# A decoder layer with 64 routed experts: the shared expert's up products moved behind the fourth and seventh pair of experts, and VectorE's chain before the first gather reordered

## The chip, the cores and the metric

One core of one Trainium2 chip runs the whole layer. The metric is the device time of one execution in microseconds, the median of three runs.

## The reference

One layer works on 256 tokens of width 1024, all in float32. Two token mixers (a gated delta rule and a causal attention) come first and add onto `h`. The part that the change touches is the mixture of experts behind them:

```python
hn = rms_norm(h, norm_ffn)                      # 256 x 1024
scores = sigmoid(hn @ w_router)                 # 64 experts
idx = top_k(scores + router_bias, 8)            # 8 of 64 per token
gates = scores of those 8 / their sum * 2.5
for e in range(64):                             # every expert: 1024 -> 256 -> 1024
    routed += (silu(hn @ we_gate[e]) * (hn @ we_up[e]) * gates[:, e]) @ we_down[e]
shared = (silu(hn @ ws_gate) * (hn @ ws_up)) @ ws_down
h = h + routed + shared
h = h + sigmoid(rms_norm(h) @ w_ple_gate) * rms_norm(p @ w_ple)
```

## The kernel before

Each engine has a program of its own, written out by hand, and they meet at counting semaphores. Nothing is scheduled automatically: the order on an engine is the order in the source. TensorE's results go to eight PSUM banks. `bank_fills` lists which bank each early product gets, and `wait_drained(engine, name)` waits until that bank has been read out.

The mixers take the first 400 us. Then the token rows are normed (`hn`) and transposed into `actT`; the router's products (L1339, L1374) give the scores; VectorE picks the top eight (L2071 to L2074), TensorE counts each token's rank within its expert by two products (L1382, L1383), and VectorE turns the ranks into positions (`posx`).

Experts are worked off two at a time, in 32 pairs. Up to 32 tokens of each expert are gathered by one-hot products with `hparts` (L1402), which holds the token rows as three bf16 parts whose sum is the float32 row (`rest_of_parts`, L2057 to L2061). Half of the gathered block is copied to `xg` by ScalarE (L888), half by VectorE (L2129, L2148). A pair is then, on TensorE:

- gate and up products from `xg` (L1445, 64 products in 128 records)
- `add_parts` of the pair before (L1415): its result `y`, split into three bf16 parts by VectorE (L2167 to L2173), is added to the rows of `h` that stand in banks 0 to 3. The first pair has nothing before it and adds a zeroed `y` by `add_whole` (L1423)
- two transposes of the hidden block (L1462), the gather for the next pair (L1402), the one-hot block's own transpose and gates (`places`, L1407, L1408)
- the down products (L1475)

`triples` runs three pairs in a hardware loop over three slots of weights in SBUF. SyncE's queue loads 6.3 MB per pair in three transfers of 2 MB, each issued once TensorE has read the old contents: gate (L514), up (L517) and down (L524). The first three pairs' weights are loaded before the loop, wherever their place in `arena` comes free.

The shared expert is computed beside the routing: `shared` (L1346) makes its gate and up products, 16 + 16 matmuls of 128x256, in banks `sh.0` and `sh.1`. All of them stand before the first pair. `open_rows` (L1354) opens the four banks into which ScalarE then places `h` (L875). The shared down products (L1365) stand behind the seventh and the thirteenth pair. In both kernels every engine reads `passes` into a register once (`value_load`, a TENSOR_LOAD): it tells whether an expert has over 32 tokens.

Of the kernel before, what the change touches and what calls it, by code (L numbers as in the profile page):

```python
# [5 lines left out]
P = 128  # L6
# [65 lines left out]
def bank_fills():  # L72
# [40 lines left out]
    f += ["e.1.1", "routerT", "router", "sh.0", "rank", "sh.1"]  # L113
    return g + [(name, LAST_BANKS) for name in f]
# [14 lines left out]
def program(nc, x, p, norm_mix, w_in, conv_w, a_log, dt_bias, gdn_norm, fox_f_bias, q_norm, k_norm,  # L129
# [3 lines left out]
    with ctx:  # L133
# [12 lines left out]
        ones = sb("ones", [P, P])  # L146
        tri = sb("tri", [P, P])
        stri = sb("stri", [P, P])
        negm = sb("negm", [P, P])
# [100 lines left out]
        spread = [spare[:, P // 2 * i:P // 2 * (i + 1)].bitcast(BF16) for i in range(SLOTS)]  # L250
        spread_last = spare[:, 256:256 + P]
        yparts = spare[:, 512:2048].bitcast(BF16).rearrange("p (k d) -> p k d", k=3)
# [3 lines left out]
        suw = at(D0 + EW, EW).rearrange("p (c f) -> p c f", c=KC)  # L256
        sdw = h[:, :, :].rearrange("p n c -> p (n c)").rearrange("p (c d) -> p c d", c=2)
        shid = [at(B0 + 5120, 256), wsm[:, :, :].rearrange("p c n -> p (c n)")]
        ssil = [at(B0 + 7168 + 256 * i, 256) for i in range(2)]
        shidT = [wrt[:, 4 * i:4 * i + 4, :].rearrange("p a b -> p (a b)").rearrange("p (c t) -> p c t", c=2) for i in range(2)]  # L260
# [63 lines left out]
        sgw_loaded, suw_loaded, sgw_read, ngain_loaded = (sem(q) for q in ("sgw_loaded", "suw_loaded", "sgw_read", "ngain_loaded"))  # L324
# [3 lines left out]
        gu_silu = sem("gu_silu")  # L328
        hidT_filled, hidT_ready = sem("hidT_filled"), sem("hidT_ready")
# [69 lines left out]
        rinv_x = [stats(NT) for _ in range(3)]  # L399
        u_s = stats(64).rearrange("p (n c) -> p n c", n=NT)  # L400
# [11 lines left out]
        gbT = stats(256)  # L412
        qk_ss = stats(32).rearrange("p (n c) -> p n c", n=NT)
# [27 lines left out]
        def _(sp):  # L441
# [108 lines left out]
            for n in range(NT):  # L550
                for j in range(2):
                    wait_drained(sp, f"e.{n}.{j}")
            sp.dma_start(suw, ws_up[0].rearrange("(q c) f -> q c f", c=KC)).then_inc(suw_loaded, 16)
# [4 lines left out]
            wait_filled(sp, "sh.0")  # L558
            wait_filled(sp, "sh.1")
            sp.wait_ge(parts_ready, NT)  # L560
            load_down(0, slice(0, 2))

            with sp.Fori(0, PAIRS // SLOTS - 1) as k:
                for s in range(SLOTS):
                    load_pair(s, bass.ds(k * 6 + (6 + 2 * s), 2), k * SLOTS + (s + 1))
# [102 lines left out]
        def _(act):  # L668
# [208 lines left out]
            place_rows(0)  # L877
            def shared_silu(n):
                wait_filled(act, f"sh.{n}")
                a.activation(ssil[n], ps(f"sh.{n}")[:, 0:DE], ACT.Silu).then_inc(gu_silu, 1)  # L880

            def shared_columns(n):
                act.wait_ge(hidT_filled, n + 1)
                a.activation(shidT[n], bank[6 + n][:, 0:DE].rearrange("p (c t) -> p c t", c=2), ACT.Copy).then_inc(hidT_ready, 1)
# [5 lines left out]
            shared_silu(0)  # L890
            place_rows(1)
            shared_columns(0)
            shared_silu(1)
            gathered(1)
            shared_columns(1)
            act.wait_ge(passes_ready, 1)
            np_act = act.value_load(passes[0:1, 0:1], min_val=1, max_val=P // CAP)
# [11 lines left out]
            def experts(r):  # L909
                with act.Fori(0, PAIRS - 1) as k:  # L910
# [6 lines left out]
            experts(0)  # L917
            def finish(r):
                for n in range(NT):
                    act.wait_ge(added, r * PAIRS + (2 * n + 2))  # L920
                    a.activation(hsum[:, n, WT:D], bank[2 * n + 1][:, :], ACT.Copy).then_inc(hsum_right, 1)
# [21 lines left out]
        def _(pe):  # L943
# [398 lines left out]
            pe.wait_ge(sgw_loaded, 16)  # L1342
            def shared(n, w, lo, chunks=range(KC)):
                o = ps(f"sh.{n}")
                for c in chunks:
                    ins = t.matmul(o[:, lo:lo + DE], actT[:, c, n * P:n * P + P], w[:, c, :], start=(c == 0), stop=(c == KC - 1))  # L1346
                return ins

            def open_rows(n, *held):

                pe.wait_ge(first_parts, 1)
                for j in range(2):
                    wait_drained(pe, held[j])
                    t.matmul(bank[2 * n + j][:, :], identb[:, :], hparts[:, 0, 0, 0:WT], start=True, stop=True).then_inc(rows_opened, 1)  # L1354

            def shared_columns(n):
                for c in range(2):
                    ins = t.transpose(bank[6 + n][:, c * P:c * P + P], shid[n][:, c * P:c * P + P], ident[:, :])
                ins.then_inc(hidT_filled, 1)

            def shared_down(n):
                pe.wait_ge(hidT_ready, n + 1)
# [5 lines left out]
            o = open_bank("router")  # L1368
            open_bank("sh.0")
            shared(0, sgw, 0, range(0, 2))  # L1370
            wait_drained(pe, "routerT")
            pe.wait_ge(folds_made, 2)
            for n in range(NT):
                ins = t.matmul(o[:, NE * n:NE * n + NE], routerT[:, n * P:n * P + P], fold64[:, :], start=True, stop=True)  # L1374
            close(ins, "router")
            shared(0, sgw, 0, range(2, KC))
            open_rows(0, "routerT", "router")
            open_bank("sh.1")
            shared(1, sgw, 0, range(0, 4))
# [4 lines left out]
            shared(1, sgw, 0, range(4, KC)).then_inc(sgw_read, 1)  # L1384
            pe.wait_ge(suw_loaded, 16)
            close(shared(0, suw, DE), "sh.0")
            shared(1, suw, DE, range(0, 4))
            for b in range(8):
                if b not in (place["rank"][0], place["sh.1"][0]):
                    pe.wait_ge(drained[b], opened[b])  # L1390
            open_rows(1, "sh.0", "rank")
            shared_columns(0)
            close(shared(1, suw, DE, range(4, KC)), "sh.1")
# [16 lines left out]
            def add_parts(s):  # L1410
                for j in range(2):
                    for k in range(3):
                        for n in range(NT):
                            hp = slice(2 * CAP * n, 2 * CAP * n + 2 * CAP)
                            ins = t.matmul(bank[2 * n + j][:, :], spread[s][hp, :], yparts[hp, k, WT * j:WT * j + WT],  # L1415
# [12 lines left out]
            wait_drained(pe, "rank")  # L1428
            pe.wait_ge(hidT_ready, 1)
            gather(1)  # L1430
            pe.wait_ge(gparts_ready, 1)
            places(slice(0, 2))
            pe.wait_ge(passes_ready, 1)
            np_pe = pe.value_load(passes[0:1, 0:1], min_val=1, max_val=P // CAP)
            def pair(s, prev, before, turn, e2, splits, columns=None):
# [3 lines left out]
                pe.wait_ge(y_ready[0], before + 1)  # L1439
# [8 lines left out]
                pe.wait_ge(y_ready[1], before + 1)  # L1448
                pe.wait_ge(place_ready, before + 1)
                if columns is not None:  # L1450
                    columns(1)
                if prev is None:
                    pe.wait_ge(last_spread, splits + 1)
# [5 lines left out]
                if columns is not None:  # L1459
                    pe.wait_ge(hidT_ready, 2)  # L1460
# [3 lines left out]
                if e2 is not None:  # L1464
                    gather(before + 2)
                pe.wait_ge(phidT_ready, before + 1)
                if e2 is not None:
                    places(e2)
                pe.wait_ge(d_loaded[s], turn * 16)
# [9 lines left out]
            def triples(r, lo, hi):  # L1479
                with pe.Fori(lo, hi) as k:  # L1480
                    for i in range(1, SLOTS + 1):
                        s = i % SLOTS
                        pair(s, i - 1, r * PAIRS + k * SLOTS + i, r * TURNS[s] + k + (2 if s == 0 else 1), bass.ds(k * 6 + (2 * i + 2), 2),
                             r * (PAIRS - 1) + k * SLOTS + i)

            def first_pair(r, columns=None):
                pair(0, None, r * PAIRS, r * TURNS[0] + 1, slice(2, 4), r, columns)
# [4 lines left out]
            wait_drained(pe, "sh.1")  # L1492
            pe.wait_ge(h_placed, 2 * NT)
            first_pair(0, shared_columns)
            triples(0, 0, 2)
            pe.wait_ge(sdw_loaded, 16)
            shared_down(0)
            triples(0, 2, 4)
            shared_down(1)
            triples(0, 4, PAIRS // SLOTS)  # L1500
            last_pair(0)
            def finish(r):
                last = r * PAIRS
                pe.wait_ge(y_ready[0], last + 1)
                pe.wait_ge(y_ready[1], last + 1)
                pe.wait_ge(last_spread, r + 1)
# [44 lines left out]
            with pe.Else():  # L1551
                with pe.Fori(1, np_pe) as r:
                    pe.wait_ge(y_ready[1], r * PAIRS + 1)
# [10 lines left out]
        def _(dve):  # L1564
# [487 lines left out]
            def rest_of_parts(n):  # L2052
# [4 lines left out]
                seq(v.tensor_tensor(hn[:, n, :], hn[:, n, :], hparts[:, 0, n, :], ALU.subtract))  # L2057
                seq(v.tensor_copy(hparts[:, 1, n, :], hn[:, n, :]))
                if n == 1:
                    shared_hidden(0)  # L2060
                v.tensor_tensor(hparts[:, 2, n, :], hn[:, n, :], hparts[:, 1, n, :], ALU.subtract).then_inc(parts_ready, 1)  # L2061

            rest_of_parts(0)
            embedding(1, 1)
            wait_drained(dve, "e.1.1")
            for j in range(2):
                v.memset(y[:, WT * j:WT * j + WT], 0.0).then_inc(y_ready[j], 1)
# [11 lines left out]
            dve.wait_ge(onehot_ready, 1)  # L2079
            for n in range(NT):  # L2080
                seq(v.tensor_tensor(gates[:, n, :], chosen[:, n, :], sg[:, n, :], ALU.mult))
                seq(v.tensor_reduce(gsum[:, n, 0:1], gates[:, n, :], AX.X, ALU.add))
# [203 lines left out]
```

## Time and profile before

| | before |
|---|---|
| median of 3 runs | 911.04 us (910.19 to 911.14) |
| the profiled execution's own time | 912.24 us |
| its span, first to last instruction | 910.5 us |
| TensorE busy | 894.6 us (98%) |
| VectorE busy | 498.6 us (55%) |
| ScalarE busy | 197.3 us (22%) |
| mean granted TensorE clock | 0.999 of full speed |
| moved by DMA | 266.26 MB, mean 292 GB/s |

The span counts from the first to the last instruction; the own time has 1.7 us more around it. Shares are averages over the whole run, and stages differ. PE is TensorE, DVE VectorE, ACT ScalarE, SP SyncE.

### The profile page before, as it was taken

Reading aid. Unit: us, or ns where it says so; the run is one execution under the profiler, and the core shown is the slowest. Engines: PE = TensorE matmul, PEld = TensorE weight load, DVE = VectorE, ACT = ScalarE, POOL = GpSimd, SP = SyncE. Lnnn points to the kernel's source line nnn. Section 1 sums busy time; section 2 is a strip of 40 time slices with the busy share of each in tenths; the row PEclk is TensorE's granted clock in tenths of the full one; section 3 lists DMA queues with packets and bytes.
Section 4 is the critical chain, followed back from the end, with each engine's and each line's share of the span. In section 5 each row is a group of like instructions: output and inputs, shape, how many; then the busy total and the mean of one; then the engine's idle time right before and its main releaser. Section 6 shows DMA issues by size and latency. Waiting matters only on the chain.

```text
span 910.5 us, 21048 instructions
## 1 busy us (share of the span) xinstructions
PE 894.6 (98%) x9202; PEld 512.3 (56%) x9202; DVE 498.6 (55%) x927; ACT 197.3 (22%) x397; POOL 46.1 (5%) x72
## 2 busy tenths in 40 slices
PE   8999999999999999999999999999999999999987
PEld 7888745455745454457555555545555555555443
DVE  3656726954586886965445344443444444444457
ACT  2214200021426651242111101111111111111122
POOL 4011100050110000020000000000000000000000
PEclk9999999999999999999999999999999999999999
DMA  8543425563151438967999999999999999999951
GB/s 262 208 154 117 160 93 167 163 203 112 74 175 47 149 114 347 361 265 278 395 420 421 421 421 418 421 423 420 418 423 422 421 422 422 423 421 421 422 226 49
DMA packets 65020, 266.26 MB, mean 292 GB/s; under 512 B 11289, under 2 KB 13962, under 8 KB 40010
## 3 DMA queue, kind: packets, MB, share of 16 engines
q1 hardware_dynamic: 64954, 265.54, 74.0%
q8 instruction: 38, 0.62, 0.3%
q14 instruction: 12, 0.10, 0.0%
q10 hardware_dynamic: 16, 0.00, 0.0%
HBM read 263.69 MB, written 1.84 MB: 292 GB/s over the span
## 4 chain that ended last, share of the span: by engine, by line
PE 82%; SPq 9%; DMA 4%; DVE 2%; ACT 1%; issue 1%; POOL 0%; DVEq 0%; ACTq 0%; POOLq 0%
PE bank L1445 18%; PE bank L982 15%; PE bank L1475 9%; PE bank L1091 9%; PE bank L972 9%; PE bank L1402 4%; DMA arena<-in_we_down 4%; PE bank L1415 3%; SPq L517 3%; SPq L514 3%; SPq L524 3%; PE bank L1524 2%; PE bank L959 2%; PE bank L1045 2%; PE bank L1346 2%; PE bank L1462 1%
## 5 line engine op out<-in xcount | busy, mean ns | idle before, releaser
L1445 PE MATMUL bank<-arena 128*32 128x256 f32 x4096 | 227.8, 379 | 4.0 <-DMA arena<-in_we_up 3.0
L1445 PEld LDWEIGHTS bank<-arena 128*32 128x32 f32 x4096 | 133.2, 110 | 105.8 <-issue 18.8
L1475 PE MATMUL bank<-arena 128*32 128x512 f32 x1024 | 116.5, 595 | 0.7 <-DMA arena<-in_we_down 0.7
L982 PE MATMUL bank<-arena 128*128 128x512 f32 x248 | 111.1, 598 | 0.0
L1091 PE MATMUL bank<-actT,arena 128*128 128x256 f32 x384 | 85.6, 381 | 0.0
L972 PE MATMUL bank<-arena,actT 128*128 128x512 f32 x192 | 83.5, 593 | 0.0
L1091 PEld LDWEIGHTS bank<-actT,arena 128*128 128x128 f32 x384 | 72.2, 191 | 10.2 <-issue 0.8
L982 PEld LDWEIGHTS bank<-arena 128*128 128x128 f32 x248 | 45.8, 190 | 53.9 <-issue 53.8
L2143 DVE SCALAR_TENSOR_TENSOR arena<-arena,gslot,bank 128x256 f32<-128x256 f32 x32 | 15.4, 480 | 100.0 <-ACT arena L901 100.0
L687 ACT ACTIVATE arena<-bank 128x512 f32<-128x512 f32 (+2 forms) x69 | 35.5, 534 | 154.7 <-PE bank L972 82.7
L901 ACT ACTIVATE arena<-bank 128x256 f32<-128x256 f32 x32 | 12.3, 384 | 260.7 <-PE bank L1445 260.2
L2158 DVE COPY arena<-bank 128x512 f32<-128x512 f32 x32 | 22.1, 691 | 80.9 <-PE bank L1475 80.9
L1475 PEld LDWEIGHTS bank<-arena 128*32 128x32 f32 x1024 | 30.2, 109 | 59.9 <-issue 57.3
L972 PEld LDWEIGHTS bank<-arena,actT 128*128 128x128 f32 x192 | 36.0, 190 | 43.2 <-issue 43.0
L2148 DVE COPY arena<-bank 128x512 f32<-128x512 f32 x31 | 21.4, 692 | 69.3 <-PE bank L1402 69.3
L1402 PE MATMUL bank<-onehot,arena 128*128 128x64 bf16 x1536 | 50.0, 193 | 0.0
L1402 PEld LDWEIGHTS bank<-onehot,arena 128*128 128x128 bf16 x1536 | 49.2, 98 | 0.5
L1415 PE MATMUL bank<-actT 64*128 64x512 bf16 x372 | 45.5, 378 | 0.0
L2169 DVE TENSOR_TENSOR arena<-arena,actT 128x1024 f32<-128x1024 f32 x31 | 38.0, 1225 | 1.1
L2173 DVE TENSOR_TENSOR actT<-arena,actT 128x1024 bf16<-128x1024 f32 x31 | 38.0, 1225 | 1.1
L959 PE MATMUL bank<-ident,arena 128*128 128x128 f32 (+1 forms) x206 | 29.4, 286 | 4.1 <-DMA arena<-in_norm_mix 2.4
L907 ACT ACTIVATE arena<-bank 128x512 f32<-128x512 f32 x32 | 19.1, 597 | 65.8 <-PE bank L1475 65.8
(322 smaller groups left out, 918.7 us busy)
## 6 DMA issues: line engine op xcount, KB each, us to landing
arena<-in_we_gate SPq DMA_DIRECT2D x32, 2048.0 KB, 22.3
arena<-in_we_up SPq DMA_DIRECT2D x32, 2048.0 KB, 24.2
arena<-in_we_down SPq DMA_DIRECT2D x32, 2048.0 KB, 22.3
arena<-in_w_in SPq DMA_DIRECT2D x17, 2048.0 KB, 8.4
arena<-in_w_branch_gdn SPq DMA_DIRECT2D x2, 2048.0 KB, 7.9
arena<-in_w_branch_fox SPq DMA_DIRECT2D x2, 2048.0 KB, 8.4
arena<-in_w_out SPq DMA_DIRECT2D x2, 2048.0 KB, 10.2
arena<-in_w_ple_gate SPq DMA_DIRECT2D x2, 2048.0 KB, 33.1
```

What stands on the lines that cost most here:

```text
L514: sp.dma_start(gu_in[s][:, 0], we_gate[0, pick].rearrange("e (q c) f -> q e (c f)", c=KC)).then_inc(gate_loaded[s], 16)
L687: a.activation(dst, ps(name)[:, 0:cols_used] if len(dst.shape) == 2 else ps(name)[:, 0:cols_used].rearrange("p (a b) -> p a b", a=dst.shap ...
L959: ins = t.transpose(o[0:w, i * P:i * P + rows_in], v, ident[0:rows_in, 0:rows_in])
L972: ins = t.matmul(o[:, :], lhs[:, c, n * P:n * P + P], w[:, c, :], start=(c == 0), stop=(c == KC - 1))
L982: ins = t.matmul(o[:, :], lhs[:, c, :], rhs[:, c, :], start=fresh and c == 0, stop=c == HC - 1, skip_group_check=not fresh)
L1091: ins = t.matmul(o[:, i * S:i * S + S], w[:, c, col:col + P], actT[:, c, :], start=(c == 0), stop=(c == KC - 1))
L1402: ins = t.matmul(bank[5 + half][:, c * P + n * 2 * CAP:c * P + (n + 1) * 2 * CAP], hparts[:, k, n, (4 * half + c) * P:(4 * half + c + 1) * P],
L1415: ins = t.matmul(bank[2 * n + j][:, :], spread[s][hp, :], yparts[hp, k, WT * j:WT * j + WT], start=False, stop=False, skip_group_check=True)
L1445: ins = t.matmul(bank[4][i * CAP:i * CAP + CAP, m * DE:m * DE + DE], xg[:, c, i * CAP:i * CAP + CAP], gu_in[s][:, m, i % 2, c * DE:c * DE ...
L1475: ins = t.matmul(bank[4 + j][i * CAP:i * CAP + CAP, :], hidT[:, c, i * CAP:i * CAP + CAP], d_in[s][:, i % 2, c * D + WT * j:c * D + WT * j ...
L2169: v.tensor_tensor(y, y, yparts[:, 0, :], ALU.subtract).then_inc(y_rest, 1)
L2173: v.tensor_tensor(yparts[:, 2, :], y, yparts[:, 1, :], ALU.subtract).then_inc(y_split, 1)
```

## The change

Eight edits, made together:

1. The shared up products leave the stretch before the first pair. They go to bank 6, eight of them before the fourth looped pair and eight before the seventh (pairs are counted from 0 in the following, so before pairs 4 and 7). The gate products of both token tiles share one bank (`sg`).
2. `parts`, `shid` and the transposes follow: VectorE multiplies the shared hidden block behind pairs 3 and 6, TensorE transposes it before pair 13, and the shared down products stand before pairs 19 and 25 (before: 7 and 13).
3. The first pair no longer adds. In it the gather for pair 1 stands where `add_whole` stood, so ahead of the transposes.
4. VectorE's chain: top eight, positions, one-hot, last bf16 part, and only then the gates, the first half of `xg`'s copy, the gates' parts and the count of passes. The two memsets of `y` are gone.
5. The bf16 parts of `y` go from `actT` to `masks` (the four constant masks, made one tensor), `wrt`, a piece of `arena` and `wsm`, so that `actT` lives on for the late up products. The third part is now two instructions of 512 columns.
6. SyncE's queue: the first pair's down weights come in two halves, `ws_up` goes into `h`, `ws_down` follows it there behind pair 6, and the loads of pairs 3 to 31 stand in the same order as before.
7. `value_load` moves: on TensorE from ahead of the first pair to between pairs 3 and 4, on ScalarE and VectorE behind the last pair.
8. `triples` is now entered six times (1, 1, 2, 2, 2 and 2 rounds of three pairs; before 2, 2 and 6).

```diff
-    f += ["e.1.1", "routerT", "router", "sh.0", "rank", "sh.1"]
+    return g + [("e.1.1", (1,)), ("routerT", (0,)), ("router", (2,)), ("sg", (7,)), ("rank", (4,))]
...
@@ SyncE
+            load_first_down(1, first_down_loaded)
+            sp.wait_ge(h_placed, 2 * NT)
             sp.dma_start(suw, ws_up[0]...).then_inc(suw_loaded, 16)
-            sp.wait_ge(sgw_read, 1)
+            sp.wait_ge(parts_ready, NT)
+            load_first_down(0, d_loaded[0])
+            sp.wait_ge(sgate_filled, NT)
             load_down(1, slice(2, 4))
-            sp.wait_ge(h_placed, 2 * NT)
+            load_pairs(0, 2)
+            load_pair(0, slice(18, 20), 7)
+            sp.wait_ge(sup_filled, NT)
             sp.dma_start(sdw, ws_down[0]...).then_inc(sdw_loaded, 16)
-            load_down(0, slice(0, 2))
...
@@ TensorE, pair
+                    if m == 0 and opening:
+                        pe.wait_ge(gu_silu, NT)
+                        pe.wait_ge(gparts_ready, 1)
+                        places(slice(0, 2))
...
+                if opening:
+                    gather(2)
+                elif prev is None:
...
@@ TensorE, order of the pairs
-            first_pair(0, shared_columns)
-            triples(0, 0, 2)
+            first_pair(0, True)
+            pe.wait_ge(h_placed, 2 * NT)
+            triples(0, 0, 1)
+            pe.wait_ge(passes_ready, 1)
+            np_pe = pe.value_load(passes[0:1, 0:1], min_val=1, max_val=P // CAP)
+            pe.wait_ge(suw_loaded, 16)
+            pe.wait_ge(xb_ready, SLOTS + 2)
+            shared_up(0)
+            triples(0, 1, 2, (shid_made, 1))
+            pe.wait_ge(xb_ready, 2 * SLOTS + 2)
+            shared_up(1)
+            triples(0, 2, 4, (shid_made, 2))
+            pe.wait_ge(xb_ready, 4 * SLOTS + 2)
+            for n in range(NT):
+                shared_columns(n)
+            triples(0, 4, 6, (hidT_ready, NT))
             pe.wait_ge(sdw_loaded, 16)
             shared_down(0)
-            triples(0, 2, 4)
+            triples(0, 6, 8)
             shared_down(1)
-            triples(0, 4, PAIRS // SLOTS)
+            triples(0, 8, PAIRS // SLOTS)
...
@@ VectorE, pair
                 output(before)
+                if shared is not None:
+                    shared_hidden(shared)
```

On TensorE, between the rank products and the first pair, the kernel before has these rows (`bank<-arena,actT 128x256` are shared products, `bank<-onehot,arena` the gather, `bank<-arena 32x256` a pair's gate and up products):

```order
L1383 MATMUL bank<-stat,ones 128x128
L1346 MATMUL bank<-arena,actT 128x256 x4
L1346 MATMUL bank<-arena,actT 128x256 [waits suw_loaded]
L1346 MATMUL bank<-arena,actT 128x256 x11
L1354 MATMUL bank<-arena,identb 128x512 [waits drained6,drained7,drained5,first_parts,drained2,drained1,drained0]
L1354 MATMUL bank<-arena,identb 128x512 [waits drained3]
L1358 MATMUL bank<-ident,arena 128x128 x2
L1346 MATMUL bank<-arena,actT 128x256 x4
L1402 MATMUL bank<-onehot,arena 128x64 [waits hidT_ready,onehot_ready,drained3,parts_ready]
L1402 MATMUL bank<-onehot,arena 128x64 x47
L1407 MATMUL bank<-identb,onehot 128x128 [waits gparts_ready]
L1408 MATMUL bank<-gparts,onehot 128x12
```

The changed kernel has these there:

```order
L1405 MATMUL bank<-stat,masks 128x128
L1364 MATMUL bank<-arena,actT 128x256 x7
L1418 MATMUL bank<-onehot,arena 128x64 [waits parts_ready,onehot_ready,drained6,drained5]
L1418 MATMUL bank<-onehot,arena 128x64 x47
L1364 MATMUL bank<-arena,actT 128x256 x2
L1459 MATMUL bank<-arena 32x256 [waits xb_ready,drained4,xa_ready,gate_loaded0]
L1459 MATMUL bank<-arena 32x256 x31
L1423 MATMUL bank<-identb,onehot 128x128 [waits gparts_ready,gu_silu]
L1424 MATMUL bank<-gparts,onehot 128x12
L1459 MATMUL bank<-arena 32x256 [waits up_loaded0]
L1459 MATMUL bank<-arena 32x256 x31
L1418 MATMUL bank<-onehot,arena 128x64 [waits onehot_ready,place_ready]
```

Twenty shared products stood between rank and gather or first pair; nine stand there now, seven of them ahead of the gather. `places` has moved into the first pair.

Between pair 3 and pair 4 the changed TensorE program has (the kernel before goes from one pair's down products straight to the next pair's gate products):

```order
L1496 MATMUL bank<-arena 32x512 [waits xa_ready]
L1496 MATMUL bank<-arena 32x512 x7
L1501 REGISTER_ALU
L1501 COMPARE_AND_BRANCH
L1517 TENSOR_LOAD passes [waits passes_ready]
L1517 ISA x2
L1376 MATMUL bank<-h,actT 128x256 [waits xb_ready,suw_loaded]
L1376 MATMUL bank<-h,actT 128x256 x7
L1501 UNCONDITIONAL_BRANCH
L1459 MATMUL bank<-arena 32x256 [waits xb_ready,y0_ready,xa_ready,gate_loaded1]
```

The register load and eight up products now stand in the middle of the stream of pairs.

On VectorE the changed kernel has these rows from the second token tile's top eight to the copy that lets the first pair begin (`posx` positions, `onehot` the one-hot block, `gsum` the gates' sums, `arena<-bank 128x512` the copy of half of `xg`):

```order
L2109 TENSOR_TENSOR stat<-stat,wsm 128x64 [waits dve_step]
L2093 CAST arena<-arena 128x1024
L2118 TENSOR_SCALAR posx<-bank 128x2x64 [waits filled4,dve_step]
L2119 TENSOR_TENSOR posx<-posx,stat 128x2x64 [waits dve_step]
L2120 TENSOR_SCALAR posx<-posx 128x2x64 [waits dve_step]
L2121 TENSOR_SCALAR posx<-posx 128x2x4 [waits dve_step]
L2124 TENSOR_TENSOR onehot<-iota,posx 128x128 [waits dve_step]
L2096 TENSOR_TENSOR arena<-arena 128x1024
L2129 TENSOR_TENSOR stat<-stat,wsm 128x64
```

Before, the gates' eight instructions stood ahead of the positions, and the passes, the gates' parts and the three splits of the second tile stood between positions and gather. Seven more instructions of the gates, the ranks' maximum and the copy follow behind the last row shown.

## Rows read from the trace of the kernel before

**Rows 1.** The page: GB/s in 40 slices of the span, 22.8 us each
```profile
GB/s 262 208 154 117 160 93 167 163 203 112 74 175 47 149 114 347 361 265 278 395 420 421 421 421 418 421 423 420 418 423 422 421 422 422 423 421 421 422 226 49
```

**Rows 2.** Windows: stretch, its length, busy us of each engine, granted clock, DMA share, GB/s
```profile
412.50:416.50 4.00, 4.00 (x22) 3.59 (x21) 2.97 (x16) 1.03 (x1) 0.00 (x0) 1.00 0.26 33
422.00:452.00 30.00, 29.01 (x488) 17.48 (x490) 9.80 (x24) 4.81 (x11) 0.00 (x0) 1.00 0.96 369
...
470.00:820.00 350.00, 350.00 (x5616) 186.66 (x5612) 155.35 (x276) 49.08 (x100) 0.00 (x0) 1.00 1.01 421
```

**Rows 3.** TensorE in order of time, last pairs: start, length, instructions, wait before
```profile
817.74 7.30 PE L1445 MATMUL bank<-arena 128*32 128x256 f32 x128
...
861.50 3.64 PE L1445 MATMUL bank<-arena 128*32 128x256 f32 x64
866.12 3.66 PE L1445 MATMUL bank<-arena 128*32 128x256 f32 x64 [0.99 <-DMA arena<-in_we_up]
...
872.20 3.64 PE L1475 MATMUL bank<-arena 128*32 128x512 f32 x32 [0.65 <-DMA arena<-in_we_down]
```

**Rows 4.** The chain that ended last: start, length, what, before pairs 1 and 7
```profile
406.76 1.06 PE bank L1346 x4
...
413.46 6.91 PE bank L1346 x32
432.75 1.92 PE bank L1423 x8
...
440.15 6.91 PE bank L1445 x128
447.06 1.40 PE bank L1415 x12
448.46 0.37 PE bank L1462 x2
448.83 1.40 PE bank L1402 x48
...
450.29 3.57 PE bank L1475 x32
...
522.43 3.63 PE bank L1365 x8
526.06 7.04 PE bank L1445 x128
```

**Rows 5.** TensorE in order of time: the first pair's wait
```profile
425.27 7.11 PE L1445 MATMUL bank<-arena 128*32 128x256 f32 x128 [0.99 <-DVE arena L2129]
```

**Rows 6.** VectorE in order of time: chosen experts, gates, positions, parts, copy
```profile
410.76 0.23 DVE L2074 TENSOR_TENSOR stat<-stat,wsm 128x64 f32<-128x64 f32 x1
411.02 0.23 DVE L2081 TENSOR_TENSOR stat<-stat,wsm 128x64 f32<-128x64 f32 x1
...
413.57 0.29 DVE L2093 TENSOR_SCALAR posx<-bank 128x128 f32<-128x128 f32 x1 [0.58 <-PE bank L1383]
...
419.99 1.22 DVE L2061 TENSOR_TENSOR arena<-arena 128x1024 bf16<-128x1024 f32 x1
...
424.33 0.69 DVE L2129 COPY arena<-bank 128x512 f32<-128x512 f32 x1 [0.49 <-PE bank L1402]
```

**Rows 7.** SyncE in order of time: start of the issue, its length, what is loaded
```profile
421.84 0.34 SPq L557 DMA_DIRECT2D h<-in_ws_down  x1
...
838.78 4.61 SPq L524 DMA_DIRECT2D arena<-in_we_down  x1
```

**Rows 8.** L524 in the windows 453.9:454 and 838.7:838.8: issue to landing
```profile
DMA to landing us min/median/max: 12.4/12.4/12.4
...
DMA to landing us min/median/max: 33.3/33.3/33.3
```

**Rows 9.** ScalarE in order of time, behind its own register load
```profile
433.72 0.39 ACT L901 ACTIVATE arena<-bank 128x256 f32<-128x256 f32 x1 [0.55 <-issue]
```

**Rows 10.** The page's DMA queues: packets, MB, share of 16 engines' span
```profile
q8 instruction: 38, 0.62, 0.3%
```

More of the change, by code:

```diff
@@ L145, in program @@
         ident = sb("ident", [P, P])
[L146 to L149, printed above, removed]
+        masks = sb("masks", [P, 4 * P])
+        ones, tri, stri, negm = (masks[:, P * i:P * i + P] for i in range(4))
         nhalf = sb("nhalf", [P, 32])
@@ L328, in program @@
         gu_silu = sem("gu_silu")
+        sgate_filled, sup_filled, shid_made = (sem(q) for q in ("sgate_filled", "sup_filled", "shid_made"))
+        first_down_loaded = sem("first_down_loaded")
         hidT_filled, hidT_ready = sem("hidT_filled"), sem("hidT_ready")
@@ L907, in output, with experts @@
                 a.activation(y[:, 0:WT], bank[4][:, :], ACT.Copy).then_inc(y_ready[0], 1)
-            def experts(r):
-                with act.Fori(0, PAIRS - 1) as k:
+            def experts(r, opening=False):
+                if opening:
+                    with act.Fori(0, 4 * SLOTS + 1) as k:
+                        hidden(k + 1)
+                        gathered(k + 2)
+                        output(k + 1)
+                    for n in range(NT):
+                        shared_columns(n)
+                with act.Fori(4 * SLOTS + 1 if opening else 0, PAIRS - 1) as k:
                     hidden(r * PAIRS + k + 1)
@@ L1366, in shared_down @@
                                        start=False, stop=False, skip_group_check=True)
-            o = open_bank("router")
-            open_bank("sh.0")
-            shared(0, sgw, 0, range(0, 2))
+            pe.wait_ge(sgw_loaded, 16)
+            open_bank("sg")
+            shared_gate(0, range(0, 2))
             wait_drained(pe, "routerT")
             pe.wait_ge(folds_made, 2)
+            o = open_bank("router")
             for n in range(NT):
@@ L1375, in _ @@
             close(ins, "router")
[L1376 to L1379, printed above, removed]
+            shared_gate(0, range(2, 5))
+            open_rows()
+            shared_gate(0, range(5, 7))
             pe.wait_ge(onehot_ready, 1)
@@ L1383, in _ @@
             close(t.matmul(o[:, 2 * NE:4 * NE], ones[:, :], chosen[:, :, :], start=True, stop=True), "rank")
[L1384 to L1393, printed above, removed]
+            shared_gate(0, range(7, KC)).then_inc(sgate_filled, 1)
+            shared_gate(1, range(0, 6))
+            for b in (5, 6):
+                pe.wait_ge(drained[b], opened[b])
             def gather(t_):
@@ L1427, in _, with pair @@
             pe.wait_ge(parts_ready, NT)
-            wait_drained(pe, "rank")
-            pe.wait_ge(hidT_ready, 1)
             gather(1)
[L1431 to L1435, printed above, removed]
+            shared_gate(1, range(6, KC)).then_inc(sgate_filled, 1)
+            def pair(s, prev, before, turn, e2, splits, opening=False, free=None):
                 pe.wait_ge(gate_loaded[s], turn * 16)
@@ L1438, in pair @@
                 pe.wait_ge(xb_ready, before + 1)
-                pe.wait_ge(y_ready[0], before + 1)
+                if opening:
+                    wait_drained(pe, "rank")
+                else:
+                    pe.wait_ge(y_ready[0], before)
                 for m, done in enumerate((pgate_filled, pgu_filled)):
@@ L1447, in pair @@
                     ins.then_inc(done, 1)
-                pe.wait_ge(y_ready[1], before + 1)
+                    if m == 0 and opening:
+                        pe.wait_ge(gu_silu, NT)
+                        pe.wait_ge(gparts_ready, 1)
+                        places(slice(0, 2))
+                if not opening:
+                    pe.wait_ge(y_ready[1], before)
                 pe.wait_ge(place_ready, before + 1)
[L1450 to L1453, printed above, removed]
+                if opening:
+                    gather(2)
+                elif prev is None:
+                    pe.wait_ge(last_spread, splits)
                     add_whole()
@@ L1463, in pair @@
                 ins.then_inc(phidT_filled, 1)
-                if e2 is not None:
+                if e2 is not None and not opening:
+                    if free is not None:
+                        pe.wait_ge(*free)
                     gather(before + 2)
@@ L1477, in pair, with triples @@
                     ins.then_inc(y_filled[j], 1)
-            def triples(r, lo, hi):
+            def triples(r, lo, hi, free=None):
                 with pe.Fori(lo, hi) as k:
@@ L2158, in output, with pair @@
                 v.tensor_copy(y[:, WT:D], bank[5][:, :]).then_inc(y_ready[1], 1)
-            def pair(following, before, e2, splits):
+            def pair(following, before, e2, splits, shared=None):
                 hidden(before)
```

208 lines of the change are left out of this document (110 added, 98 removed).

## The prediction

> **What bounds the kernel now.** I read the page first. From slice 21 to slice 38 DMA moves 418 to 423 GB/s and never more [rows 1]; over 470 to 820 us TensorE is busy 350.0 of 350.0 us at the full granted clock while DMA stands at a share of 1.01 [rows 2]. So both are full through the pairs, and the question is which of them ends last.
>
> The chain of waits gives TensorE's price of a pair: 6.91 + 1.40 + 0.37 + 1.40 + 0.06 + 3.57 = 13.71 us, from the gate products at 440.15 to the next at 453.86 [rows 4]. A pair's weights are 6.29 MB, which at 421 GB/s take 14.94 us. DMA is thus 1.2 us slower per pair and lives on its lead of three loaded pairs. The landings show the lead being eaten: a down load lands 12.4 us after its issue at 453.9, and 33.3 us after it at 838.8 [rows 8].
>
> The end shows when it is gone. Pair 28 starts at 817.74; three unstalled pairs would start pair 31 at 858.87, and it starts at 861.50. Inside it TensorE waits for the up weights and then for the down weights, whose products begin at 872.20 [rows 3], just as that load lands (838.78 + 33.3 = 872.1) [rows 7, 8]. Unstalled they would begin at 858.87 + 6.91 + 1.40 + 0.37, plus 0.6 as an estimate for ScalarE's copy between transposes and down products, so at 868.1. The late weights therefore cost 4.1 us and all of it in the last three pairs; up to there TensorE's own work sets the time.
>
> The stretch before the first pair matters for both. DMA moves only 33 GB/s over 412.5 to 416.5 and 369 over 422 to 452 [rows 2]: the queue waits for TensorE to release the slots.
>
> **The change, part by part: TensorE up to pair 1.** Before, from the shared products' start at 406.76 to pair 1 at 440.15 it takes 33.4 us [rows 4].
> - The sixteen up products are 32 records, the price of the row of 32 shared records at 413.46: 6.91 us, removed here and paid back inside the stream [rows 4].
> - `add_whole` goes for good: 1.92 us [rows 4].
> - Four transposes of the shared hidden block move to pair 13: 0.6 us here (an estimate from 0.37 for two [rows 4]), and 0.6 again there.
> - What stays (gate products, router, opened rows, rank, gather, pair 0) is 33.4 - 6.91 - 1.92 - 0.6 and less the 0.99 us that the first pair waited for VectorE [rows 5], some 23 us. Without a wait pair 1 would start at 429.7; the sum of the single pieces gives 429.2. I take 429.2, since the rest is small gaps that waits will swallow.
> - New wait one, VectorE. The top eight end at 411.0 as before. The rank products stand at about the same place, so positions run from about 411.9 to 413.0, one-hot and last part to 414.4 (pieces of 0.28 and 1.22 us), the eight gate instructions take 2.0 us (411.02 to 413.0 before), the maximum 0.3, the copy 0.69: 417.5 [rows 6]. TensorE reaches the first pair at about 417.0, so it waits 0.8 us with the semaphore, about what it waits now.
> - New wait two, ScalarE. With the gather ahead of the transposes, nothing but the copy of the transposed block stands between transposes and down products: 0.7 us.
>
> Pair 1 then starts at 429.2 + 1.5 + 0.2 = 430.9, 9.25 us earlier.
>
> **TensorE in the stream.** Plus 6.91 for the up products and 0.6 for the transposes. The register load between pairs 3 and 4 now stands bare. It did not stand out before: the first pair waited 0.99 us beside it [rows 5], and on ScalarE the gap behind its load was 0.55 [rows 9]. It may cost nothing if the sequencer runs ahead, at most 1.0; I take 0.9, the nearer row. An entry to `triples` cost 0.13: behind the shared down products the gate and up products take 7.04 us instead of 6.91 [rows 4]; three more entries give 0.4. TensorE's own path: -9.25 + 6.91 + 0.6 + 0.9 + 0.4 = -0.4 us.
>
> Costed at nothing: VectorE's product of the shared block stands ahead of the split of `y` behind pairs 3 and 6 and waits for the up products. The split then ends some 4.8 us into the next pair, and TensorE wants it 6.9 us into it [rows 4]; without those 2.1 us of cover it would cost what it lacks. The split's last part in two pieces (+0.15 us) and the new homes lie under the same cover. The register loads behind the last pair lie under the last addition, which TensorE does first.
>
> **DMA.** At 421.84 the queue still has `ws_down`, one pair's down weights and 29 whole pairs to send: 185.6 MB [rows 7]. In the changed kernel the same bytes are left when the second pair's down load is released by the last gate product, at about 417.0. That is 4.8 us earlier. If the queue is as inefficient while short as it is now (369 instead of 421 GB/s over 30 us loses 3.7 us [rows 2]), the last down load lands at 867.3. TensorE wants it at 868.1 - 0.4 = 867.7. The two meet, with 0.4 us of slack; less loss at the start gives up to 3.7 us more. The inserted work at pairs 4 and 7 delays the issue of loads by 4.5 and 3.6 us; the lead by then is over 5 us more than an empty queue's, growing by 1.2 per pair [rows 8], so I expect no hole.
>
> **The sum.** 4.1 us of late weights go and TensorE's path is 0.4 shorter: 4.5 us. The profiled execution's span goes from 910.5 to 906.0 and its own time from 912.24 to 907.7. It stands 1.2 above the median of the runs, so the median goes from 911.04 to 906.5. The tail behind the last pair keeps its length.
>
> **The rivals.**
> - *DMA still ends last.* The slack is 0.4 us. If the queue runs dry once more behind the inserted products, or loses more at the start, the last pairs wait again: with 2 to 3 us of such loss the gain is 1.9 to 2.9, 908.1 to 909.1. For it speaks that the first 30 us already run at 369 instead of 421 GB/s [rows 2]; against it that gate, up and down of pair 3 are now released up to 9 us earlier while only 4.8 is needed. 0.22.
> - *The first pair does not start so early.* VectorE's chain to the copy is one line of 21 instructions that wait for one another. Every us by which it ends after 417.5 costs one us of TensorE's path. At 2 us, 908.5. The durations are those of [rows 6], so little speaks for it. 0.07.
> - *More than the sum.* Register load hidden and both new waits near zero: 2.4 us more from TensorE, and DMA early enough to allow it: 904.1 to 905.5. 0.12.
> - *Slower: the loops.* Six entries to `triples` instead of three, and code that is new at each. The instruction queue's 38 packets take 0.3% of 16 engines' span, so about 1.15 us each [rows 10]. If each of the three added entries stalls TensorE for two packets behind the full data queue, that is 6.9 us: 2.4 slower than now, 913.4. It decides from 1.5 us per added entry on. Against it: the entry at 526.06, with DMA full, cost 0.13 [rows 4]. 0.04.
> - *Slower otherwise*, above all an order of waits that I misread. 0.03.
>
> The Trainium skill's page "Runtime: NRT & Kernel Launch", section "Instruction fetch mechanics", speaks for the loops' rival: it says that a taken branch to code outside the fetched pages must wait for a DMA of that page, and that this makes control flow at run time dear. By that rule the price is the rival's; by the row just named the sum stands.
>
> **How the numbers follow.** Forecast 0.52, rivals as given. The median that I predict is 906.5. The forecast's own bounds are the register load (0 to 1.0) and the waits (0.5 either way): 905.4 to 907.5. To hold 8 in 10 the range takes in most of the first rival and of the third: 904.6 to 909.0. About 0.2% (1.8 us) is what a measurement of this kernel can tell from no change. Faster than 909.2: 0.88. Within 0.2%: 0.06. Slower: 0.06.
>
> **What would show it.** Pair 1's gate products at 430.9 in the chain instead of 440.15; pair 4 at about 4.9 us earlier than before, pair 7 at 1.3, pair 13 at 0.5. No wait of TensorE for `in_we_up` or `in_we_down` at the end. A gap of 0.9 us before the up products of pair 4. The last down load landing before 867.7. The forecast is wrong if the waits for weights are there again at the last pairs, if pair 1 starts after 432, or if gaps stand at the entries to the loops.

## The result and the profile after

| | before | changed |
|---|---|---|
| median of 20 runs each | 911.03 us | 908.52 us |
| lowest and highest | 909.06 to 911.93 | 907.17 to 910.81 |
| the profiled execution's own time | 912.24 us | 908.87 us |
| its span | 910.5 us | 907.1 us |

The medians are 2.5 us apart, where 4.5 was forecast. The ratio is 0.9976 (95% interval 0.9970 to 0.9983), which stands for 2.2 us (1.5 to 2.7). The time lies inside the range, and the gain is about half of the forecast.

The chain that ended last in the changed kernel (start, length, what), from VectorE's copy to pair 1, then around the up products and in front of pair 7:

```profile
416.64 0.61 DVE arena L2135
417.25 0.32 issue
417.57 3.66 PE bank L1459 x64
...
426.50 0.27 PE bank L1479 x2
...
426.79 0.39 ACT arena L914
...
431.03 6.91 PE bank L1459 x128
...
468.60 3.57 PE bank L1496 x32
472.17 3.65 PE bank L1376 x16
475.82 7.04 PE bank L1459 x128
...
517.09 3.65 PE bank L1376 x16
520.74 7.04 PE bank L1459 x128
```

L1459 is the gate and up products, L1496 the down products, L1376 the up products of the shared expert. Pair 1 starts at 431.03, 9.1 us earlier than the 440.15 of [rows 4]. VectorE's chain sets the first pair's start at 417.57, and ScalarE's copy (L914) the pace behind the transposes, as forecast. The up products follow pair 3's down products at once (468.60 + 3.57 = 472.17): the register load between them does not show. TensorE's sequencer (the q of the row) ran it at 469.7, in the middle of the down products, for 492 ns:

```profile
L1517 PEldq TENSOR_LOAD <-passes x1: 492/492/492, 469.7 to 469.7; - x1
```

TensorE in order of time at the last pairs, with its waits, to be read against [rows 3]:

```profile
816.91 7.09 PE L1459 MATMUL bank<-arena 128*32 128x256 f32 x128
...
858.05 3.64 PE L1459 MATMUL bank<-arena 128*32 128x256 f32 x64
862.45 3.66 PE L1459 MATMUL bank<-arena 128*32 128x256 f32 x64 [0.76 <-DMA arena<-in_we_up]
868.80 3.64 PE L1496 MATMUL bank<-arena 128*32 128x512 f32 x32 [0.92 <-DMA arena<-in_we_down]
```

Pair 28 starts 0.8 us earlier than before. The stream now runs unhindered up to pair 31 (before, up to pair 28), but there TensorE still waits for both weights. Four views of DMA: the windows (length, busy us by engine, granted clock, DMA share, GB/s), the issue of the last down load, its time to landing, and the page's row of instruction packets:

```profile
422.00:452.00 30.00, 29.52 (x496) 15.91 (x490) 12.93 (x26) 4.09 (x9) 0.00 (x0) 1.00 1.01 410
470.00:820.00 350.00, 350.00 (x5511) 187.89 (x5504) 154.39 (x294) 48.34 (x99) 0.00 (x0) 1.00 1.01 420
```
```profile
834.80 4.63 SPq L528 DMA_DIRECT2D arena<-in_we_down  x1
```
```profile
DMA to landing us min/median/max: 33.9/33.9/33.9
```
```profile
q8 instruction: 54, 0.88, 0.4%
```

The queue's start is better than before (410 GB/s against 369 [rows 2]), and yet the last down load lands at 834.80 + 33.9 = 868.7 where 867.3 was forecast. There are 54 instruction packets where the kernel before had 38 [rows 10].

From issues and times to landing of all loads I worked out one number per trace: how much longer than 28 pairs of 14.94 us DMA takes from the landing of pair 3's down weights to that of pair 31's (less 2.5 us where `ws_down` passes in between). It is 2.4 us before and 6.3 in the changed kernel. One landing usually follows another after 4.97 us. In the changed kernel three single landings come 1.1 us late, at 508.8, 617.1 and 722.9, which is 13 to 33 us behind an entry to `triples`. The last landing is 1.3 us late without an entry near it; before, the last one is 1.0 us late as well.

### The profile page after: what moved, and what is told of

Its sections match the earlier page's. It is cut to its first block, busy times and chain, and to the rows that moved or that the text cites. A ratio compares the mean times of both kernels' runs of the same rounds, so it can differ in the third digit from the quotient of the medians.

```text
span 907.1 us, 21011 instructions
## 1 busy us (share of the span) xinstructions
PE 893.0 (98%) x9193; PEld 510.5 (56%) x9194; DVE 499.2 (55%) x955; ACT 196.9 (22%) x397; POOL 46.0 (5%) x72
## 4 chain that ended last, share of the span: by engine, by line
PE 85%; SPq 6%; DMA 4%; DVE 2%; ACT 1%; issue 1%; POOL 0%; DVEq 0%; ACTq 0%; POOLq 0%
PE bank L1459 20%; PE bank L1002 15%; PE bank L1496 10%; PE bank L1111 9%; PE bank L992 9%; PE bank L1418 4%; DMA arena<-in_we_down 4%; PE bank L1431 4%; PE bank L1557 2%; SPq L521 2%; PE bank L979 2%; SPq L518 2%; PE bank L1065 2%; SPq L528 2%; PE bank L1479 1%; PE bank L1376 1%
## 5 line engine op out<-in xcount | busy, mean ns | idle before, releaser
L1459 PE MATMUL bank<-arena 128*32 128x256 f32 x4096 | 227.4, 379 | 1.1 <-DMA arena<-in_we_up 0.8
L1459 PEld LDWEIGHTS bank<-arena 128*32 128x32 f32 x4096 | 132.7, 110 | 101.6 <-issue 18.3
L1496 PE MATMUL bank<-arena 128*32 128x512 f32 x1024 | 116.5, 595 | 0.9 <-DMA arena<-in_we_down 0.9
L1496 PEld LDWEIGHTS bank<-arena 128*32 128x32 f32 x1024 | 30.2, 109 | 60.2 <-issue 57.3
L2199 DVE TENSOR_TENSOR arena<-arena,masks 128x1024 f32<-128x1024 f32 x31 | 38.0, 1226 | 1.1
L979 PEld LDWEIGHTS bank<-ident,arena 128*128 128x128 f32 (+1 forms) x206 | 25.1, 147 | 14.2 <-issue 7.3
```

The costliest lines, as they stand in the source:

```text
L979: ins = t.transpose(o[0:w, i * P:i * P + rows_in], v, ident[0:rows_in, 0:rows_in])
L1459: ins = t.matmul(bank[4][i * CAP:i * CAP + CAP, m * DE:m * DE + DE], xg[:, c, i * CAP:i * CAP + CAP], gu_in[s][:, m, i % 2, c * DE:c * DE ...
L1496: ins = t.matmul(bank[4 + j][i * CAP:i * CAP + CAP, :], hidT[:, c, i * CAP:i * CAP + CAP], d_in[s][:, i % 2, c * D + WT * j:c * D + WT * j ...
L2199: v.tensor_tensor(y, y, yhigh, ALU.subtract).then_inc(y_rest, 1)
```

## The experiments

Each kernel ran beside runs of the kernel before on the same chip, and ratios are to those runs (medians 910.47, 910.65 and 910.67 us on three chips). The new kernels have 5 to 11 runs each.

**Three more entries in the kernel before** (`b_entries`).

```diff
-            triples(0, 0, 2)
+            triples(0, 0, 1)
+            triples(0, 1, 2)
...
-            triples(0, 4, PAIRS // SLOTS)
+            triples(0, 4, 6)
+            triples(0, 6, 8)
+            triples(0, 8, PAIRS // SLOTS)
```

> The kernel before with its stream of pairs cut into six entries to `triples` (1, 1, 2, 2, 2, 2 rounds) as in the changed kernel, and nothing else changed. Theory L (loops): each new entry makes TensorE's queue fetch new code, and those packets share the 16 DMA engines with the weights. The changed kernel has 54 instruction packets against 38, and in its trace the weights' landings are 1.1 us late behind every entry; 5.8 us of such delays after 447 us against 2.9 before. By L this kernel has about 53 instruction packets, its last down load lands 2 to 3 us later and it is 2 to 3.5 us slower than the kernel before: 913 to 914.5. Rival S (short queue): what was lost was lost in the first 30 us; then the entries cost only TensorE's 0.13 us each where TensorE waits anyway: within 0.5 us of the kernel before, 911.0 to 911.5.

913.57 us against 910.47, ratio 1.0035 (1.0023 to 1.0047): 3.1 us slower. TensorE at its last pairs (the same view as above) now waits for up weights from pair 27 on:

```profile
807.52 3.66 PE L1445 MATMUL bank<-arena 128*32 128x256 f32 x64 [0.53 <-DMA arena<-in_we_up]
...
867.16 3.66 PE L1445 MATMUL bank<-arena 128*32 128x256 f32 x64 [0.99 <-DMA arena<-in_we_up]
```
```profile
q8 instruction: 54, 0.88, 0.4%
```

On TensorE itself an added entry costs nothing. The chain at the one before pair 4 has the down products followed at once by gate and up products of the usual 6.91 us:

```profile
477.03 3.57 PE bank L1475 x32
480.60 6.91 PE bank L1445 x128
```

Four weight landings are 1.2 to 1.4 us late (at 484.8, 546.0, 656.7 and 797.4, which is 4 to 45 us behind an entry). One thing expected did not show: the last down load lands at 872.1, as in the trace of the kernel before, and not 2 to 3 us later. This trace's stream also started 2.7 us earlier (pair 3's down weights at 448.7 instead of 451.4), so the two traces alone do not tell. The last up weights, for which TensorE waits, land 1.0 us later (867.1 against 866.1).

By the times, theory L holds and S falls: the order and number of products are those of the kernel before.

**DMA relieved, in both kernels** (`b_freed`, `a_freed`). The loads of pairs 3, 4 and 5 bring one expert's weights instead of two.

```diff
+            for s in range(SLOTS):
+                load_pair_half(s, 6 + 2 * s, s + 1)
```

> The kernel before with the loads of pairs 3, 4 and 5 cut to the weights of one expert each (the other half of the slot keeps older weights, so those three experts are computed with wrong weights): 9.4 MB or 22 us less for DMA, so that DMA cannot end last. It measures TensorE's own path. If the ledger of the prediction is right, 4.1 us of waits go: 906.9 (L and S alike). If less than 3 us go, the late weights cost less in the typical run than in the profiled one, whose own time was 1.2 us over the median.

907.63 us against 910.47, ratio 0.9970 (0.9958 to 0.9982): 2.8 us, not 4.1. TensorE waits for no weights.

> The changed kernel with the same three half loads (three experts computed with wrong weights). Its own path by the ledger: the traces show pair 28 start 0.8 us earlier than before, and at the end waits of 0.76 and 0.92 us plus some lengthening remain. So about 2 us go: 906.0 to 906.8, 0.4 to 0.9 us less than the kernel before with the same loads cut. If instead it is as slow as the changed kernel (908.5), TensorE's own path and not DMA sets its end.

906.66 us against 910.47, ratio 0.9958 (0.9944 to 0.9971). TensorE's own path is thus 1.0 us shorter in the changed kernel (907.63 to 906.66; 0.4 to 0.9 was expected), and late weights still cost the changed kernel 1.3 us, as each kernel stands to the runs of before beside it (3.8 us faster here, 2.5 there; 1.6 if one goes by the ratios).

**Four more entries in the changed kernel** (`a_entries`).

```diff
-            triples(0, 2, 4, (shid_made, 2))
+            triples(0, 2, 3, (shid_made, 2))
+            triples(0, 3, 4, (shid_made, 2))
...
-            triples(0, 8, PAIRS // SLOTS)
+            triples(0, 8, 9)
+            triples(0, 9, PAIRS // SLOTS)
```

(and rounds 4 to 6 and 6 to 8 alike)

> The changed kernel with four more entries to `triples` (ten instead of six), nothing else. L: some 20 more instruction packets, landings 2.5 to 4 us later at the end, TensorE's own 0.5 us hidden in that: 2.5 to 4 us slower than the changed kernel, 911 to 912.5. S: 0 to 0.5 us slower than the changed kernel, 908.5 to 909.0.

911.52 us against 910.47, ratio 1.0010 (1.0001 to 1.0019), some 3 us over the changed kernel, which stands at 0.9976. The whole gain is gone. It has 75 instruction packets.

**One entry fewer in the kernel before** (`b_one`).

```diff
             shared_down(0)
-            triples(0, 2, 4)
             shared_down(1)
-            triples(0, 4, PAIRS // SLOTS)
+            triples(0, 2, PAIRS // SLOTS)
```

> The kernel before with both shared down products behind pair 6, so that `triples` is entered twice instead of three times. L: 4 to 5 instruction packets fewer, landings about 1 us earlier at the end, 0.13 us less on TensorE: 0.8 to 1.2 us faster than the kernel before (of some 2.8 that its late weights cost). S: no change, within 0.3 us.

909.35 us against 910.65, ratio 0.9987 (0.9974 to 1.0000): 1.3 us, where L expected 0.8 to 1.2 and S nothing, at the edge of what can be told. 33 packets.

**Straight code instead of loops** (`b_straight`). The first four rounds of the kernel before are written out.

```diff
-            triples(0, 0, 2)
+            straight(0, 2)
...
-            triples(0, 2, 4)
+            straight(2, 4)
```

> The kernel before with its first four rounds of three pairs written out as straight code on TensorE (two hardware loops fewer, one entry instead of three), nothing else. 
913.71 us against 910.67, ratio 1.0032 (1.0020 to 1.0044): 3.0 us slower with two entries fewer and 48 packets. So it is not the branch but code that TensorE runs for the first time. The size is above the 1 to 2.5 us that I expected for two more bodies. In its one trace the last down load lands 0.7 us later than before (872.75 against 872.07), so the trace shows less of the delay than the times do.

**Fewer entries in the changed kernel** (`m4`, `m3`, `m3b`). In `m4` both up products stand behind pair 3, all transposes behind pair 9, both down products behind pair 15; VectorE, ScalarE and SyncE follow, and `shared_hidden` waits for both up products.

```diff
             shared_up(0)
-            triples(0, 1, 2, (shid_made, 1))
-            pe.wait_ge(xb_ready, 2 * SLOTS + 2)
             shared_up(1)
-            triples(0, 2, 4, (shid_made, 2))
-            pe.wait_ge(xb_ready, 4 * SLOTS + 2)
+            triples(0, 1, 3, (shid_made, 2))
+            pe.wait_ge(xb_ready, 11)
             for n in range(NT):
                 shared_columns(n)
-            triples(0, 4, 6, (hidT_ready, NT))
+            triples(0, 3, 5, (hidT_ready, NT))
             pe.wait_ge(sdw_loaded, 16)
             shared_down(0)
-            triples(0, 6, 8)
             shared_down(1)
-            triples(0, 8, PAIRS // SLOTS)
+            triples(0, 5, PAIRS // SLOTS)
```

> The changed kernel with fewer entries: both up products behind pair 3, all transposes behind pair 9, both down products behind pair 15, so four entries to `triples` (1, 2, 2, 5 rounds) instead of six. L: about 43 instruction packets, landings 2 us earlier, TensorE no longer waits for weights and has 0.26 us less of entries: 906.4 to 906.9, what the changed kernel has with DMA relieved. S: 908.5 as the changed kernel, or slower, as 6.9 us of products in one place hold back the loads for longer.

906.67 us against 910.65, ratio 0.9955 (0.9941 to 0.9968). This is the time of `a_freed`, and DMA is no bound any more. Not all of the 1.8 us to the changed kernel are weights that come earlier: TensorE's own path is 0.7 us shorter too, as two blocks of shared products in one gap take less than in two (first pair's start to last pair's start: 439.8 us in `m4`, 440.5 in `a_freed`). The medians of these two kernels, which ran on different chips, do not show that 0.7. TensorE at the last pair of `m4` waits for ScalarE's copy alone:

```profile
856.55 7.09 PE L1459 MATMUL bank<-arena 128*32 128x256 f32 x128
865.89 3.64 PE L1496 MATMUL bank<-arena 128*32 128x512 f32 x32 [0.47 <-ACT arena L914]
```

`m3` has both up products directly behind pair 0 (shown beside `m4`; the wait for `xb_ready` ahead of them becomes 2):

```diff
-            triples(0, 0, 1)
             shared_up(0)
             shared_up(1)
-            triples(0, 1, 3, (shid_made, 2))
+            triples(0, 0, 3, (shid_made, 2))
```

> As m4, but both up products directly behind pair 0, three entries (3, 2, 5 rounds). L alone: 1 us better for DMA than m4, so 906.3 to 906.8. S: here the queue is still short; the next gate load is held back by 6.9 us and issued when the queue has just run dry (in the changed kernel it is issued at 434.7 and the load before it lands at 441.6), so DMA loses 2 us at the start on top of that: 907.5 to 909. Both can hold: then about 907.5.

906.79 us against 910.65, ratio 0.9957 (0.9943 to 0.9971), with 0.7 us of waits for up weights left in its trace and 38 packets. The time is not the 907.5 of "both can hold". DMA did lose at the start, though, and by somewhat more than the 2 us that S expected. The windows of 430 to 475 us, `m4` and then `m3`:

```profile
430.00:475.00 45.00, 45.00 (x693) 25.28 (x686) 19.44 (x37) 5.89 (x12) 0.00 (x0) 1.00 1.01 420
430.00:475.00 45.00, 45.00 (x680) 27.12 (x680) 18.36 (x34) 5.29 (x11) 0.00 (x0) 1.00 0.99 395
```

At 395 instead of 420 GB/s, 45 us lose 2.7 us, and the last up weights land at 860.9 instead of 859.0. All but the 0.7 us of waits lay under DMA's slack. Whether some tenths of it stand in the median, the intervals don't tell.

`m3b` has transposes and down products together behind pair 15 (beside `m4`):

```diff
-            triples(0, 1, 3, (shid_made, 2))
-            pe.wait_ge(xb_ready, 11)
+            triples(0, 1, 5, (shid_made, 2))
+            pe.wait_ge(xb_ready, 17)
             for n in range(NT):
                 shared_columns(n)
-            triples(0, 3, 5, (hidT_ready, NT))
             pe.wait_ge(sdw_loaded, 16)
+            pe.wait_ge(hidT_ready, NT)
             shared_down(0)
```

> As m4, but transposes and both down products in one place behind pair 15, three entries (1, 4, 5 rounds); TensorE waits there about 0.7 us for ScalarE's copy. L: DMA is no bound any more, so one entry less saves only 0.13 us and the wait costs 0.7: 0.4 to 0.6 us slower than m4. If DMA still bounds m4, m3b is equal or faster.

907.11 us against 910.65, ratio 0.9963 (0.9949 to 0.9976), 0.4 us over `m4` as expected; its trace shows 0.8 us of waiting for ScalarE's copy. The difference is within both intervals.

The number worked out above, beside packets and bodies of three pairs in TensorE's code. One trace each, and the start differs by up to 3 us between traces (448.2 to 451.4), so single values do not rank kernels that lie close together. Of the medians, 911.03 and 908.52 are of the 20 runs each, the others of the experiments:

| kernel | bodies | packets | over 28 pairs, us | median, us | waits for weights at the end |
|---|---|---|---|---|---|
| `b_one` | 2 | 33 | 1.8 | 909.35 | some |
| before | 3 | 38 | 2.4 | 911.03 | yes |
| `b_straight` | 5 | 48 | 3.5 | 913.71 | yes |
| `b_entries` | 6 | 54 | 5.0 | 913.57 | yes |
| `m3b` | 3 | 38 | 1.7 | 907.11 | no |
| `m3` | 3 | 38 | 3.6 | 906.79 | some |
| `m4` | 4 | 43 | 3.4 | 906.67 | no |
| changed | 6 | 54 | 6.3 | 908.52 | some |
| `a_entries` | 10 | 75 | 7.9 | 911.52 | yes |

Each body adds about 5 packets. The row of DMA's windows over 470 to 820 us goes the same way: 422 GB/s in `b_one`, 421 with 38 to 48 packets, 420 with 54 and 75.

## Why the prediction was off

The direction, the place of the bound and the start of the stream came as forecast. The late weights were mis-sized, TensorE's path gained more than forecast, and the step that failed is DMA's: the added entries were charged to TensorE only, and DMA's pace was taken to be unchanged.

- *TensorE up to pair 1*: 430.9 forecast, 431.03 measured. Both new waits are there, ScalarE's at 0.5 us and VectorE's at 0.4. The close match is in part luck: with the 0.2 us beside them the waits were put at 1.7 us and are 0.9, and without them pair 1 would start at 430.1, not at 429.2.
- *TensorE in the stream*: -0.4 forecast, -1.0 measured (the relieved kernels). The register load, for which I took 0.9 us, costs nothing here: TensorE's sequencer reads it while the engine still works on the products ahead of it, and the 0.99 us of [rows 5] ended with VectorE's copy. The 0.13 us (7.04 instead of 6.91) are not the price of an entry, as the prediction had it: they stand behind blocks of shared products alone, and an entry without such a block, in `b_entries`, costs nothing. A block of up products takes 3.65 us instead of 3.45, which takes back some of the gain.
- *The late weights*: 4.1 forecast, 2.8 measured. The sum was made against one execution that was 1.2 us over the median, and the excess sat in this very term: from the first pair's start to the last pair's down products that execution took 446.9 us and the relieved kernel's 443.0, so in it the late weights did cost 4.0. Up to pair 3 `b_entries` and `b_one` do what the kernel before does, and in their traces pair 3's down weights land at 448.7 and 448.2, before at 451.4. Subtracting 1.2 from the result at the end did not mend this, since the gain was read from the same execution.
- *DMA* is the step that failed. The same bytes start earlier, as forecast, and the start is even better: pair 3's down weights land 9.8 us earlier, 7.3 if one allows for `ws_down`, which now comes later, against the 4.8 that I took. (Some of that is the late start of the trace before: against the 448.7 of `b_entries` it is 7.1, or 4.6 with `ws_down` allowed for, which is what I took.) But I costed the three added entries only on TensorE (0.4 us) and let DMA's pace be the same from there on. It lost 3.9 us more than before over the 28 pairs (6.3 against 2.4), so the last down load landed 3.4 us earlier instead of 4.8, and 1.3 us of waits stayed. The rival "DMA still ends last" had the right outcome for a wrong reason: the queue did not run dry (over 422 to 452 us DMA's share is 1.01). The rival of the loops named the instruction packets, but put their price on TensorE as a stall, with 0.04. That bodies of code cost DMA time is shown by `b_entries`, `a_entries` and `b_straight`, each about 3 us slower; that without two of them the waits go, by `m4`.
- *The signs named ahead*: the waits for weights at the last pairs are there, so that sign of being wrong came true; the others, a start after 432 and gaps at the entries, did not. Pair 4 starts 5.4 us earlier (4.9 forecast). Pairs 7 and 13 start 5.3 and 8.4 us earlier where the list has 1.3 and 0.5: it left out that the shared down products, 3.63 us each, no longer stand ahead of them.

The sum as measured: 2.8 of late weights before, plus 1.0 of TensorE's path, less 1.3 that still wait: 2.5 us. The 1.3 that the late weights were put too high weigh as much as the 1.3 that stayed; 0.6 more from TensorE's path makes up for part.

On the Trainium skill's page "Runtime: NRT & Kernel Launch", section "Instruction fetch mechanics": the stall behind a taken branch that I quoted did not show (6.91 us for the gate and up products behind an added entry in `b_entries`). The same section says that an engine's sequencer fetches code in blocks of 16 KiB by a DMA queue of its own and that the cost is mostly hidden. The traces agree with the blocks (54 packets are 0.88 MB), and TensorE does not stall for them (in `b_entries` 13.71 us from pair to pair behind each added entry, as before, until the weights come late). Where weights bound the kernel the cost is not hidden: `b_entries` is 3.1 us slower.

What stays open: why 1 us of delay stays per body. A packet takes an estimated 1.1 us of one of 16 DMA engines (0.4% of 16 spans over 54 packets). If a 2 MB load has landed only when the slowest engine is through, five packets on different engines would delay the landing by one packet's time. That fits the late landings of 1.1 us, but the traces as I read them do not say which engine carries which packet, and no run tests it. Nor is it settled how much of the start's variation between traces (448.2 to 451.4) belongs to the kernel and how much to the execution.

## What to carry to other kernels

Where a stream of loads is full to its end, new code counts against it too: each separately written body of the loop costs here 0.8 to 1.5 us (`a_entries`, `b_entries`, `b_one`, `b_straight`). So shared work is better put in few gaps (`m4`: two gaps fewer, 1.8 us faster than the changed kernel by the medians, of which some 0.7 is TensorE's own by the traces). A gain that is read from waits near the end of one execution should be checked against how far that execution stands from the median, for here the late weights held all of the 1.2 us between that execution and the median. A term's price is bounded well by taking its cause away in both kernels, as the two relieved ones did.

## What the runs showed of the hardware

- A loop's code is fetched once: ten rounds over two bodies need 33 packets in all, ten over ten bodies 75. Going around again adds none.
- A branch into another loop costs TensorE no time: 6.91 us for the products behind an added entry in `b_entries`, 6.91 without one.
- A register load (TENSOR_LOAD) between two blocks of products cost TensorE no time here: it ran at 469.7, and the row of the up products begins at 472.17, where the row before ends.
- Over 470 to 820 us weights came in at 420 to 422 GB/s in all nine kernels that load them whole.
